# Two-block hybrid kernel on eight cores: shared chunk sums, turned V and token-major split gates

## Chip, cores and metric

The kernel runs as one program on the 8 cores of one Trainium2 chip. Each core computes 128 of the 1024 tokens (with a halo of 16 tokens in front, and the 128 keys before that) and does the recurrence of the state-space branch for all positions that its tokens depend on. No data passes between cores. The metric is the device time of the slowest core in microseconds. The profile is one execution, shown for the slowest core.

## What is computed

The reference is two blocks on a sequence of 1024 tokens of width 1024, all in float32. Cut to what matters here:

```python
# first block
h = rmsnorm(x, norm_mix_pre)
q, k, v, u, g_attn, g_ssm = split(h @ w_in)
y_attn = sliding_window_attention(q, k, v, sinks, rel_bias) @ w_attn_branch
z = gelu(s5_ssm(u, ...))                 # 32 groups of 16 channels, 64 complex states each
y_ssm = (z * sigmoid(z @ w_glu)) @ w_ssm_branch
x = x + rmsnorm((sigmoid(g_attn) * y_attn + sigmoid(g_ssm) * y_ssm) @ w_out, norm_mix_post)
x = x + rmsnorm(square(relu(rmsnorm(x, norm_mlp_pre) @ w_ff_in)) @ w_ff_out, norm_mlp_post)
# second block
p = rmsnorm(x, norm_g) @ w_in_2
u, v, z_a, x_b, b_g, c_g, z_b, x_c, z_c, g_a, g_b, g_c = split(p)
merged = sum(sigmoid(g) * (branch(...) * silu(z)) @ w_p  for the branches a, b, c)
out = rmsnorm(x + merged @ w_o, final_g)
```

## The kernel before

**Tiling.** Most products are d-major: a 128x128 block of weights is stationary, up to 144 token columns move (`wide`, L553 to L560), and a result has features on partitions and tokens in columns. The weights come as 96 panels of 16 blocks (1 MB each) through six slots of `raw`; SP issues them in order, each when the panel six before it has been used (`panel`, L461). `WORK` (L72 to L170) writes down TensorE's order by hand, and a planner gives each piece of it the next of the eight PSUM banks in turn; `begin` waits until the bank's last owner has been evicted. Signals between engines are semaphores that `filled` (TensorE done) and `freed` (evicted) wait for.

**Start.** The input of the recurrence, `u`, is computed token-major in eight strided chunks (`u_part`, L609). Both operands are split into a high and a low part in fp32r, and three products hi*hi, lo*hi, hi*lo of 512 columns are summed: 24 products a chunk. The root of the mean square of each chunk's tokens is made beside it: ScalarE squares, VectorE sums (`x_sum`), one matmul with ones (`x_sums`, `ss`, L602), one VectorE eviction a chunk (`x_mean`, L1216), and two roots by a power on GpSimd (`rsqrt`, L1543), for chunks 0 to 3 and 4 to 7. The second root stands in GpSimd's program behind the powers of the recurrence's factor up to 8.

**Window and attention.** `n0` sums the squares of the 272 window tokens by eight matmuls, and ScalarE and VectorE make the root (`root`); VectorE scales `XN` (L1248) and goes on with the state-space products `M1i` and `FXr` (L1251 to L1260), then the softmax of units 0 and 1 (L1274 to L1288), evictions, units 2 and 3, the states `V` (L413), `FXi`, and the scan over chunks (L1328 to L1372). TensorE does the queries and keys, the scores `s`, V token-major by 32 products (`vt`, L692), the transposes `ut` (L700) and `et`, the states `v`, then for each unit the transposed probabilities, a gate and the weighted sum; the kernel coefficients `kt` (L727) come behind unit 1. `y` (L763) needs the scan's `H`, and the shifted copies of `Kt`.

**Norms.** `n1` and `n3` sum the squares of an output in four pairs of matmuls, one pair behind each weight piece (`sums_follow`, L590); `n2` and `n4` are eight matmuls each (`mean_square`, L579) behind the second `fi` and the second `cx`. `stay_warm` (L562) fills TensorE's wait for `n1` and `n3`.

**Second block.** After the projections `bb`, `bz`, `au`, `az` come the gates `ga`, `gb`, `gc` (12 panels of 16 fp32 products of 128 columns), the branch products `cp`, `bp`, `ap`, and the output product `w3`, which is token-major and split in hi and lo parts: ScalarE copies half panels to `WH` (`w_high`, L1148), VectorE subtracts to `WL` (`w_low`, L1488), four half slots each. `x2` is added to it in PSUM through the identity (L862).

Of the kernel before, what the change touches and what calls it, by code (L numbers as in the profile page):

```python
# [65 lines left out]
SPLIT = [("w3", i) for i in range(4)]  # L66
# [8 lines left out]
SUMS_AFTER = {0: (0, 1), 1: (2, 3), 2: (4,), 3: (5,), 4: (6,), 5: (7,)}  # L75
# [6 lines left out]
def sums_follow(key, i):  # L82

    if i:
        work((key, 0) if i == 1 else (key + "_more", i), int(i == 1))


def sums_end(key):
    work((key + "_more", 4), 0)


for _t in range(TAU):
    work(("u", _t), 1, *((("u", 0), ("u", 1)) if _t == TAU - 1 else ()))
    for _s in SUMS_AFTER.get(_t, ()):
        work(("ss", _s))
    if _t == 1:
        work(("brow", 0))
    if _t == 5:
        work(("n0", 0))
# [5 lines left out]
work(("vt", 0), 1, ("kv", 0))  # L105
for _i in range(8):
    work(("ut", _i))
work(("s", 2), 2)
# [25 lines left out]
for _i in range(4):  # L134
    work(("wo", _i), 1, ("wo", _i))
    sums_follow("n1", _i)
sums_end("n1")
# [4 lines left out]
for _i in range(4):  # L142
# [3 lines left out]
    sums_follow("n3", _i)  # L146
sums_end("n3")
# [14 lines left out]
for _n, _c in (("bb", 2), ("bz", 2), ("au", 2), ("az", 2), ("ga", 4), ("gb", 4), ("gc", 4)):  # L162
    for _i in range(_c):
        work((_n, _i), 1, (_n, _i))
for _n in ("cp", "bp", "ap"):
    for _i in range(4):
        work((_n, _i), 1, *(((_n, _i // 2),) if _i % 2 else ()))
# [5 lines left out]

DONE, BANK, TURN, BEFORE, PANEL_END = {}, {}, {}, {}, {}
# [15 lines left out]

for _n in ("n1", "n3"):
    DONE[_n, 0] = DONE[_n + "_more", 4]

# [9 lines left out]
def hybrid_kernel(nc, io, out):  # L203
# [4 lines left out]
    with ctx:  # L208
# [17 lines left out]
        XN, SQN = at("XN", [P, KD, NKEY], 64), at("SQN", [P, KD, NKEY], 72.5)  # L226
# [3 lines left out]
        sq, sqs = at("sq", [P, 2, KD, P], 172), at("sqs", [P, 2, P], 188)  # L230
# [59 lines left out]
        GT = {n: then("G2" + n, [P, KD, OWN]) for n in "abc"}  # L290
        assert _place[0] <= 202, _place[0]
        fin = at("fin", [P, 2, W4], 118)
        M, MM = at("M", [P, KD, OWN], 72.5), at("MM", [P, 2, OWN], 90)
# [24 lines left out]
        RN = at("RN", [P, NKEY], 122.5)  # L318
        MS = at("MS", [P, NKEY], 190)
# [7 lines left out]
        def tiles(key, width):  # L327
# [17 lines left out]
        xn_sq, xn_ready = sem("xn_squared"), sem("xn_normed")  # L345
# [15 lines left out]
        NORM = {n: {s: sem(f"{n}_{s}") for s in ("o", "og", "sq", "rt", "x", "gain", "normed", "raw")}  # L361
                for n in ("win", "mix", "pre1", "mlp", "pre2", "last")}
# [4 lines left out]
        vec_ready = {n: sem(f"{n}_vec") for n in "abc"}  # L367
        m2_ready, mh_ready, ml_ready = sem("m2_ready"), sem("m2_hi"), sem("m2_lo")
# [91 lines left out]
        def _(sp):  # L460
            def panel(p):  # L461
                if PREVIOUS[p] in (PANEL["u", 0], PANEL["u", 1]):
                    sp.wait_ge(wu_lo, KW * (PREVIOUS[p] + 1))
                elif PREVIOUS[p] is not None:
# [3 lines left out]
                sp.dma_start(raw[:, SLOT[p], :], io["panels"][p]).then_inc(w_in[SLOT[p]], 16)  # L468
# [35 lines left out]
            filled(sp, ("ss", TAU - 1))  # L504
# [32 lines left out]
        def _(pe):  # L537
# [41 lines left out]
            def mean_square(key, sq_, n, ready, parts=(KD,)):  # L579

                begin(key)
                k0 = 0
                for i, m in enumerate(parts):
                    pe.wait_ge(ready, i + 1)
                    for k in range(k0, k0 + m):
                        last = mm(psum(key)[:, 0:n], ones[:], sq_[:, k, 0:n], start=(k == 0), stop=(k == KD - 1))  # L586
                    k0 += m
                end(last, key)

            def sums_follow(name, i, n, ready):  # L590

                if i == 0:
                    return
# [1235 lines left out]
```

## Time and profile before

| | us |
|---|---|
| listed runs | 516.92, 516.34, 493.6 (median 516.34) |
| the profiled execution, its own time | 493.26 |
| its span, first to last instruction, slowest core | 491.6 |
| spans of the eight cores | 488.6 to 491.6 |
| busy TensorE / VectorE / ScalarE / GpSimd | 465.9 / 204.2 / 136.1 / 120.1 |

PE is TensorE's matmuls, PEld its weight loads, DVE is VectorE, ACT ScalarE, POOL GpSimd, SP the engine that issues the DMAs. An fp32 product appears as two matmul records, an fp32r product and a transpose as one. A matmul's own duration is longer than the distance to the next, as they overlap: rates are read from the distance between starts or from the time of a whole group. The granted clock (PEclk) is a share of 2.4 GHz. A share of busy time is an average over stages with different limits, so each stage is read by itself.

### The profile page before, as it was taken

Reading aid. Unit: us, or ns where it says so; the run is one execution under the profiler, and the core shown is the slowest. Engines: PE = TensorE matmul, PEld = TensorE weight load, DVE = VectorE, ACT = ScalarE, POOL = GpSimd, SP = SyncE. Lnnn points to the kernel's source line nnn. Section 1 sums busy time; section 2 is a strip of 40 time slices with the busy share of each in tenths; the row PEclk is TensorE's granted clock in tenths of the full one; section 3 lists DMA queues with packets and bytes.
Section 4 is the critical chain, followed back from the end, with each engine's and each line's share of the span. In section 5 each row is a group of like instructions: output and inputs, shape, how many; then the busy total and the mean of one; then the engine's idle time right before and its main releaser. Section 6 shows DMA issues by size and latency. Waiting matters only on the chain.

```text
span 491.6 us, 9955 instructions; the slowest of 8 cores (488.6 to 491.6 us)
## 1 busy us (share of the span) xinstructions
PE 465.9 (95%) x3686; PEld 440.3 (90%) x3686; DVE 204.2 (42%) x309; ACT 136.1 (28%) x272; POOL 120.1 (24%) x174
## 2 busy tenths in 40 slices
PE   0999999997999999999999999999999999999995
PEld 0778898996898999899999999998979999999994
DVE  3876997989995230622222000006254110000384
ACT  4846221785472413311111011102021023010322
POOL 2468998869980100100000000000000000000000
PEclk9999999999999899999999999999999999999999
DMA  7894138204389697367799887773697998998821
GB/s 211 279 311 179 37 129 301 85 3 172 99 85 317 202 365 252 114 230 279 262 253 336 305 283 267 267 259 115 229 291 258 335 307 293 275 353 306 299 95 44
DMA packets 24705, 111.62 MB, mean 227 GB/s; under 512 B 6507, under 2 KB 10452, under 8 KB 12500
## 3 DMA queue, kind: packets, MB, share of 16 engines
q1 hardware_dynamic: 23932, 110.34, 68.0%
q10 hardware_dynamic: 728, 0.65, 0.5%
q8 instruction: 32, 0.52, 0.5%
q14 instruction: 13, 0.11, 0.1%
HBM read 108.65 MB, written 1.15 MB: 223 GB/s over the span
## 4 chain that ended last, share of the span: by engine, by line
PE 81%; DVE 11%; DMA 2%; issue 2%; ACT 1%; DVEq 0%; SPq 0%; POOLq 0%; ACTq 0%
PE acc L559 47%; PE acc L806 13%; PE acc L619 3%; PE acc L622 3%; PE acc L625 3%; DMA raw<-in_panels 2%; PE acc L586 2%; PE acc L692 1%; PE acc L826 1%; PE acc L723 1%; DVE W L1340 1%; DVE tr L1339 1%; DVE W L1336 1%; PE acc L657 1%; DVE tr L1335 1%
## 5 line engine op out<-in xcount | busy, mean ns | idle before, releaser
L559 PEld LDWEIGHTS acc<-xh,raw 128*128 128x128 f32 x1280 | 149.7, 191 | 2.0 <-issue 2.0
L559 PE MATMUL acc<-xh,raw 128*128 128x128 f32 (+1 forms) x1280 | 150.6, 280 | 0.8 <-DVE xh L1412 0.8
L806 PE MATMUL acc<-HID,raw 128*128 128x144 f32 x512 | 63.2, 286 | 0.0
L806 PEld LDWEIGHTS acc<-HID,raw 128*128 128x128 f32 x512 | 62.9, 190 | 0.0
L559 PE MATMUL acc<-XN,raw 128*128 128x144 f32 x320 | 41.1, 289 | 0.5 <-DVE V L413 0.5
L559 PEld LDWEIGHTS acc<-XN,raw 128*128 128x128 f32 x320 | 40.1, 192 | 1.3 <-issue 1.3
L1183 DVE SCALAR_TENSOR_TENSOR MS<-acc,RM 128x144 f32<-128x144 f32 x2 | 0.6, 308 | 82.3 <-ACT RM L899 82.3
L619 PE MATMUL acc<-WUH,XPH 128*128 128x512 f32 x64 | 19.9, 432 | 11.6 <-ACT WUH L929 11.6
L1543 POOL TENSOR_TENSOR rstd<-rstd,half_neg 128x1 f32<-128x1 f32 x1 | 0.6, 563 | 119.9 <-DVE rstd L1525 119.9
L1543 POOL TENSOR_TENSOR lnr<-lnr,half_neg 128x1 f32<-128x1 f32 x1 | 0.6, 577 | 107.6 <-DVE lnr L1452 107.6
L619 PEld LDWEIGHTS acc<-WUH,XPH 128*128 128x128 f32 x64 | 12.5, 201 | 15.4 <-issue 13.1
L1085 ACT ACTIVATE SQ<-acc 128x288 f32<-128x288 f32 x8 | 3.3, 410 | 77.9 <-PE acc L806 58.8
L1424 DVE TENSOR_TENSOR R<-R,RH 128x288 f32<-128x288 f32 x16 | 7.3, 458 | 38.2 <-ACT R L1109 38.0
L1509 DVE TENSOR_TENSOR M<-acc,G2c 128x256 f32<-128x256 f32 x4 | 1.7, 425 | 47.7 <-PE acc L559 47.7
L1109 ACT ACTIVATE R<-acc 128x288 f32<-128x288 f32 x16 | 6.5, 409 | 51.5 <-PE acc L559 51.5
L622 PE MATMUL acc<-WUH,XPL 128*128 128x512 f32 x64 | 18.0, 404 | 0.0
L625 PE MATMUL acc<-WUL,XPH 128*128 128x512 f32 x64 | 18.0, 404 | 0.0
L559 PE MATMUL acc<-xg,raw 128*128 128x144 f32 x128 | 17.0, 289 | 1.0 <-DVE xg L1412 0.9
L559 PEld LDWEIGHTS acc<-xg,raw 128*128 128x128 f32 x128 | 16.0, 190 | 1.7 <-issue 1.7
L1201 DVE TENSOR_REDUCE sqs<-sq 128x128 f32<-128x1024 f32 x8 | 15.8, 1988 | 1.6 <-ACT sq L911 1.6
L559 PE MATMUL acc<-MG,raw 128*128 128x144 f32 x128 | 16.2, 286 | 0.0
L559 PEld LDWEIGHTS acc<-MG,raw 128*128 128x128 f32 x128 | 15.9, 190 | 0.0
(335 smaller groups left out, 736.3 us busy)
## 6 DMA issues: line engine op xcount, KB each, us to landing
raw<-in_panels SPq DMA_DIRECT2D x94, 1024.0 KB, 6.4
xp<-in_x_strided SPq DMA_DIRECT2D x8, 512.0 KB, 11.5
XN<-in_x_window SPq DMA_DIRECT2D x1, 1088.0 KB, 9.0
raw<-in_panels SPq DMA_DIRECT2D x2, 512.0 KB, 9.1
b_scr<-brow ACTq DMA_DIRECT2D x1, 612.0 KB
xres<-in_x_window SPq DMA_DIRECT2D x1, 576.0 KB, 7.0
wst<-in_w_s SPq DMA_DIRECT2D x1, 512.0 KB, 9.9
fin<-in_final_row SPq DMA_DIRECT2D x1, 512.0 KB, 9.4
```

The source lines that it names most:

```text
L559: last = mm(tiles(key, n)[:, j, :], panel(p)[:, at_ + j * kb + k, :], x(k), start=(k == 0), stop=(k == kb - 1))
L586: last = mm(psum(key)[:, 0:n], ones[:], sq_[:, k, 0:n], start=(k == 0), stop=(k == KD - 1))
L619: mm(dst, XPH[:, t % 2, KW * h + k, :], halves(h, WUH)[:, k, :], start=(h == 0 and k == 0), stop=False)
L622: mm(dst, XPL[:, t % 2, KW * h + k, :], halves(h, WUH)[:, k, :], start=False, stop=False)
L625: last = mm(dst, XPH[:, t % 2, KW * h + k, :], halves(h, WUL)[:, k, :], start=False, stop=(h == 1 and k == KW - 1))
L657: last = mm(psum(("s", u), 2)[0:QT_ROWS, o:o + SPAN], QT[hp, j, n * QT_ROWS:(n + 1) * QT_ROWS], KT[hp, n * QT_ROWS:n * QT_ROWS + SPAN], st ...
L692: last = mm(psum(("vt", 0))[:, n * P:(n + 1) * P], XN[:, k, t0:t0 + P], panel(p)[:, KD + k, :], start=(k == 0), stop=(k == KD - 1))
L723: last = mm(psum(("v", i))[:, j * P:(j + 1) * P], ET[:, a, g2].rearrange("p r n -> p (r n)"), U[:, 2 * a + g2, :], start=True, stop=True)
L806: last = mm(tiles(("fo", i), N1)[:, j, :], panel(p)[:, k, :], HID[:, BLOCKS * h + k, :], start=(h == 0 and k == 0), stop=(h == 1 and k == ...
L1109: A(R[i % 2][:], tiles(("fi", i), N1), ACT.Relu).then_inc(evicted[BANK["fi", i]], 1)
L1201: nc.vector.reduce_sum(sqs[:, t % 2, :], sq[:, t % 2].rearrange("p k h -> p h k"), AX.X).then_inc(x_summed, 1)
L1424: link(TT(R[i % 2][:], R[i % 2][:], over_k(RH[:], 2, N1), ALU.mult))
```

## The change

The diff does these things:

- The sums of chunks 0 to 3 and of 4 to 7 go to one PSUM bank each, and one VectorE eviction takes four of them (`x_means`); `sqs` has four slots. `x_means(1)` stands ahead of `M1r`.
- The window's root is no longer made from the window's squares. The eight columns of `ssb`, which hold the roots of the chunks' tokens, are multiplied with a repeated identity (`RS`), and one product with ones spreads them over the partitions (`n0`, inside chunk 7). VectorE scales `XN` with it from PSUM.
- V is computed d-major (8 products of 272 columns, `vd`), evicted by ScalarE, and turned by four transposes behind `ut`.
- `kt` moves from behind unit 1 to behind unit 2.
- The squares of the norms are added on VectorE (`sums_so_far`, `whole_sum`) and `n1`, `n3` take three matmuls, `n2`, `n4` one.
- The gates become token-major: `x2` normalised is split once (`X2H`, `X2L`), the 12 gate panels go through the same hi/lo half slots as `w3`, and SP may reload their slots after VectorE's low part. `cp`, `bp`, `ap` become token-major with 512 columns, `M` too, and eight transposes (`mt`) turn it for `w3`.
- Only the used quarter of the `pw` panel is loaded.

```diff
-SPLIT = [("w3", i) for i in range(4)]
+SPLIT = [(name, i) for name in ("ga", "gb", "gc", "w3") for i in range(4)]
...
-SUMS_AFTER = {0: (0, 1), 1: (2, 3), 2: (4,), 3: (5,), 4: (6,), 5: (7,)}
+SUMS_AFTER = {0: (0,), 1: (1, 2, 3), 2: (4,), 3: (5,), 4: (6,), 5: (7,)}
...
 for _t in range(TAU):
+    if _t == TAU - 1:
+        work(("n0", 0))
     work(("u", _t), 1, *((("u", 0), ("u", 1)) if _t == TAU - 1 else ()))
...
-    if _t == 5:
-        work(("n0", 0))
...
-work(("vt", 0), 1, ("kv", 0))
+work(("vd", 0), 1, ("kv", 0))
 for _i in range(8):
     work(("ut", _i))
+work(("vt", 0))
...
-    if _u == 1:
+    if _u == 2:
         work(("kt", 0))
...
+                elif PREVIOUS[p] in SPLIT_NO:
+                    sp.wait_ge(w_lo, 2 * (SPLIT_NO[PREVIOUS[p]] + 1))
...
+            def mean_square(key, norm):
+                begin(key)
+                pe.wait_ge(NORM[norm]["sum"], 1)
+                end(mm(psum(key)[:, 0:N1], ones[:], SQ[:, 0, :], start=True, stop=True), key)
...
+            def mean_square_late(key, norm):
+                begin(key)
+                pe.wait_ge(NORM[norm]["sum"], 1)
+                mm(psum(key)[:, 0:N1], ones[:], SQ[:, 0, :], start=True, stop=False)
+                pe.wait_ge(NORM[norm]["sq"], 4)
+                mm(psum(key)[:, 0:N1], ones[:], SQ[:, 6, :], start=False, stop=False)
+                end(mm(psum(key)[:, 0:N1], ones[:], SQ[:, 7, :], start=False, stop=True), key)
...
                 for h in range(2):
+                    if t == TAU - 1 and h == 1:
+                        begin(("n0", 0))
+                        pe.wait_ge(rs_spread, 1)
+                        end(mm(psum(("n0", 0))[:, 0:NKEY], ones[:], RS[:], start=True, stop=True), ("n0", 0))
...
-            begin(("vt", 0))
-            for n, t0 in enumerate(VT_AT):
-                for k in range(KD):
-                    last = mm(psum(("vt", 0))[:, n * P:(n + 1) * P], XN[:, k, t0:t0 + P], panel(p)[:, KD + k, :],
-                              start=(k == 0), stop=(k == KD - 1))
-            end(last, ("vt", 0))
+            begin(("vd", 0))
+            for k in range(KD):
+                last = mm(psum(("vd", 0))[:, 0:NKEY], panel(p)[:, KD + k, :], XN[:, k, :], start=(k == 0), stop=(k == KD - 1))
+            end(last, ("vd", 0))
...
+            begin(("vt", 0))
+            freed(pe, ("vd", 0))
+            for n, t0 in enumerate(VT_AT):
+                last = nc.tensor.transpose(psum(("vt", 0))[:, n * P:(n + 1) * P], VD[:, t0:t0 + P], ident[:])
+            end(last, ("vt", 0))
...
+            def half_panel(dst, p, h, j, hi_of, lo_of, first, last_one, lo_wait=None):
+                s = half_slot(p, j)
+                pe.wait_ge(w_lo, 2 * SPLIT_NO[p] + j + 1)
+                hi, lo = (t[s][:].rearrange("p (b m) -> p b m", m=W4) for t in (WH, WL))
+                for k in range(2):
+                    x = hi_of[:, 4 * h + 2 * j + k, :]
+                    mm(dst, x, hi[:, k, :], start=first and k == 0, stop=False, skip_group_check=True)
+                    mm(dst, x, lo[:, k, :], start=False, stop=False, skip_group_check=True)
...
+            for name in ("ga", "gb", "gc"):
+                for n in range(2):
+                    begin((name, n))
+                    for h in range(2):
+                        for j in range(2):
+                            last = half_panel(psum((name, n)), PANEL[name, 2 * n + h], h, j, X2H, X2L, h == 0 and j == 0,
+                                              h == 1 and j == 1)
...
+            merged_turned(0)
...
+            merged_turned(1)
...
+            for t in range(5):
+                w_high(2 * t + 2, 0)
+                w_high(2 * t + 2, 1)
+                w_high(2 * t + 3, 0)
+                gate_out(t)
+                w_high(2 * t + 3, 1)
+            gate_out(5)
...
-            root("n0", "win", NKEY, RN)
+            dve.wait_ge(rs_ready, 2)
+            dve.wait_ge(consts_in, 32)
+            TT(RS[:].rearrange("p (h t) -> p h t", t=TAU),
+               ident[:, P - NKEY // TAU:].rearrange("p (h o) -> p h o", o=1).to_broadcast([P, NKEY // TAU, TAU]),
+               ssb[:].rearrange("p (o t) -> p o t", o=1).to_broadcast([P, NKEY // TAU, TAU]), ALU.mult).then_inc(rs_spread, 1)
+            filled(dve, ("n0", 0))
...
+            def sums_so_far(norm):
+                for i in (1, 2):
+                    dve.wait_ge(NORM[norm]["sq"], i + 1)
+                    link(TT(SQ[:, 0:2, :], SQ[:, 0:2, :], SQ[:, 2 * i:2 * i + 2, :], ALU.add))
+                TT(SQ[:, 0, :], SQ[:, 0, :], SQ[:, 1, :], ALU.add).then_inc(NORM[norm]["sum"], 1)
...
+            def whole_sum(norm):
+                dve.wait_ge(NORM[norm]["sq"], 2)
+                for m in (4, 2):
+                    link(TT(SQ[:, 0:m, :], SQ[:, 0:m, :], SQ[:, m:2 * m, :], ALU.add))
+                TT(SQ[:, 0, :], SQ[:, 0, :], SQ[:, 1, :], ALU.add).then_inc(NORM[norm]["sum"], 1)
...
```

## Rows read from the trace of the kernel before

**Rows 1.** The page, part 1: busy us, share of the span, instructions.
```profile
PE 465.9 (95%) x3686; PEld 440.3 (90%) x3686; DVE 204.2 (42%) x309; ACT 136.1 (28%) x272; POOL 120.1 (24%) x174
```

**Rows 2.** Windows: stretch, length, busy us by engine, granted clock, DMA share, GB/s.
```profile
119.60:151.40 31.80, 30.91 (x280) 28.75 (x280) 28.95 (x27) 14.18 (x19) 25.06 (x17) 0.95 0.65 132
408.60:451.50 42.90, 42.90 (x386) 42.90 (x385) 0.69 (x1) 5.89 (x13) 0.00 (x0) 1.00 0.92 308
420.00:424.00 4.00, 4.00 (x38) 4.00 (x37) 0.00 (x0) 0.38 (x1) 0.00 (x0) 1.00 1.03 203
436.00:444.00 8.00, 8.00 (x74) 8.00 (x73) 0.00 (x0) 0.77 (x2) 0.00 (x0) 1.00 1.00 348
```

**Rows 3.** The merged chain that ended last: start us, us, what.
```profile
43.28 0.91 PE acc L619 x4
...
104.50 0.69 DVE V L413
...
151.46 3.69 PE acc L763 x128
...
187.75 0.49 PE acc L598 x4
...
211.23 1.96 PE acc L586 x16
```

**Rows 4.** Waits of DVE from 80 to 152: total us, times, longest.
```profile
DVE W L1328 <- DVE FXi L1323: 0.8, 1, 0.8
```

**Rows 5.** Timeline from 28 to 92: start us, us, instructions, [idle before <-releaser].
```profile
28.59 1.05 POOL L1543 TENSOR_TENSOR ssb<-ssb,half_neg 128x4 f32<-128x4 f32 x1 [1.93 <-DVE ssb L1218]
...
49.49 2.29 DVE L1240 TENSOR_TENSOR M1r<-Bbr,Ar 128x2048 f32<-128x2048 f32 x1
51.66 3.91 PE L586 MATMUL acc<-SQN,ones 128*128 128x272 f32 x16
52.01 2.25 POOL L1604 TENSOR_TENSOR PWr<-PWr 128x16 f32<-128x16 f32 x1
54.22 0.21 POOL L1605 TENSOR_TENSOR ct<-PWx 128x16 f32<-128x16 f32 x1
56.57 1.21 DVE L1207 TENSOR_TENSOR XPL<-xp,XPH 128x1024 fp32r<-128x1024 f32 x1
59.88 3.73 DVE L1248 SCALAR_TENSOR_TENSOR XN<-XN,vec,RN 128x272 f32<-128x272 f32 x8
63.53 2.42 DVE L1251 TENSOR_TENSOR M1i<-Bbi,Ar 128x2048 f32<-128x2048 f32 x1
64.19 2.66 POOL L1543 TENSOR_TENSOR ssb<-ssb,half_neg 128x4 f32<-128x4 f32 x1 [0.39 <-POOL PWx L1611]
...
80.73 0.99 DVE L1274 SCALAR_TENSOR_TENSOR prob<-acc,bias 72x800 f32<-72x800 f32 x1 [2.62 <-PE acc L657]
81.08 7.41 PE L692 MATMUL acc<-raw,XN 128*128 128x128 f32 x64
88.33 3.66 PE L700 MATMUL acc<-ident,UT 128*128 128x128 f32 x32
```

**Rows 6.** Timeline at the kernel coefficients.
```profile
119.91 0.42 PE L736 MATMUL acc<-FXr,BBr 128*32 128x128 f32 x8 [2.57 <-DVE FXi L1323]
```

**Rows 7.** Timeline behind `n1`: residual on DVE, squares on ACT.
```profile
205.25 0.76 DVE L1417 TENSOR_TENSOR x<-O,xres 128x576 f32<-128x576 f32 x1
...
207.63 0.68 ACT L1099 ACTIVATE SQ<-x 128x576 f32<-128x576 f32 x1 [0.84 <-DVE x L1417]
```

**Rows 8.** Lines L1153 and L1493: instructions, ns min/median/max, first and last start.
```profile
L1153 ACT ACTIVATE WH<-raw x8: 1040/1046/1061, 460.6 to 480.5; 128x1024 fp32r<-128x1024 f32 x8
...
L1493 DVE TENSOR_TENSOR WL<-raw,WH x8: 1218/1219/1226, 467.3 to 481.9; 128x1024 fp32r<-128x1024 f32 x8
```

**Rows 9.** Timeline of the second block.
```profile
356.07 7.03 PE L826 MATMUL acc<-raw,xh 128*128 128x512 f32 x16
...
472.94 1.95 PE L862 MATMUL acc<-ident,x 128*128 128x128 f32 x16
```

More of the change, by code:

```diff
@@ L161 @@
 work(("sg", 0))
-for _n, _c in (("bb", 2), ("bz", 2), ("au", 2), ("az", 2), ("ga", 4), ("gb", 4), ("gc", 4)):
-    for _i in range(_c):
+for _n in ("bb", "bz", "au", "az"):
+    for _i in range(2):
         work((_n, _i), 1, (_n, _i))
+for _n in ("ga", "gb", "gc"):
+    for _i in range(2):
+        work((_n + "_part", _i), 0, (_n, 2 * _i))
+        work((_n, _i), 1, (_n, 2 * _i + 1))
 for _n in ("cp", "bp", "ap"):
-    for _i in range(4):
-        work((_n, _i), 1, *(((_n, _i // 2),) if _i % 2 else ()))
+    for _i in range(2):
+        work((_n, _i), 1, (_n, _i))
+for _i in range(2):
+    work(("mt", _i))
 for _i in range(2):
@@ L170 @@
     work(("w3", _i), 1, ("w3", 2 * _i + 1))
+SUM_KEY = {t: ("ss", t // 4) if t % 4 == 0 else ("ss_more", t) for t in range(TAU)}
 DONE, BANK, TURN, BEFORE, PANEL_END = {}, {}, {}, {}, {}
@@ L851, in _ @@
             end(last, ("sg", 0))
-            for name, n in (("bb", 2), ("bz", 2), ("au", 2), ("az", 2), ("ga", 4), ("gb", 4), ("gc", 4)):
-                project(name, n, False)
+            for name in ("bb", "bz", "au", "az"):
+                project(name, 2, False)
+            def half_panel(dst, p, h, j, hi_of, lo_of, first, last_one, lo_wait=None):
[6 more added lines that the diff above has]
+                    mm(dst, x, lo[:, k, :], start=False, stop=False, skip_group_check=True)
+                if lo_wait is not None:
+                    pe.wait_ge(lo_wait, 2 * h + j + 1)
+                for k in range(2):
+                    last = mm(dst, lo_of[:, 4 * h + 2 * j + k, :], hi[:, k, :], start=False, stop=last_one and k == 1,
+                              skip_group_check=True)
+                if j == 0:
+                    last.then_inc(w_half, 1)
+                return last
@@ L854, in _ @@
             for n, v in (("c", PY), ("b", CV), ("a", UA)):
                 pe.wait_ge(vec_ready[n], 1)
-                for i in range(4):
-                    wide((n + "p", i), PANEL[n + "p", i // 2], 8 * (i % 2), KW, OWN, rows(v, 0, OWN))
+                for m in range(2):
+                    p = PANEL[n + "p", m]
+                    begin((n + "p", m))
+                    panel_in(pe, p)
+                    for k in range(KW):
+                        last = mm(psum((n + "p", m)), v[:, k, :], panel(p, KW)[:, k, :], start=(k == 0), stop=(k == KW - 1))
+                    end(last, (n + "p", m))
@@ L859, in _, with merged_turned @@
+            def merged_turned(m):
+                begin(("mt", m))
+                pe.wait_ge(m2_ready, m + 1)
+                for k in range(4):
+                    f = slice((4 * m + k) * P, (4 * m + k + 1) * P)
+                    last = nc.tensor.transpose(psum(("mt", m))[:, k * P:(k + 1) * P], M[:, f], ident[:])
+                end(last, ("mt", m))
+            merged_turned(0)
             for n in range(2):
@@ L994, in _ @@
                   ).then_inc(evicted[BANK["ut", i]], 1)
+            filled(act, ("vt", 0))
+            A(VT[:].rearrange("p n d -> p (n d)"), psum(("vt", 0)), ACT.Copy).then_inc(evicted[BANK["vt", 0]], 1)
             def gate(i):
@@ L1227, in _ @@
             x_sum(3)
-            for t in range(4):
-                x_mean(t)
+            x_means(0)
             x_low(3)
             x_sum(4)
-            x_mean(4)
             for t in range(4, TAU):
@@ L1588, in _ @@
             link(TT(T1, T1, T2, ALU.add))
-            for t in range(4):
-                freed(pool, ("ss", t))
+            freed(pool, ("ss", 0))
             rsqrt(ssb[:, 0:4], 4, rs_ready)
```

241 lines of the change are left out of this document (114 added, 127 removed).

## The prediction

> **What bounds the kernel now.** I read the page first, then the windows by stage, the merged chain of waits, the waits of VectorE, and last the timelines of the places that the diff touches.
>
> The page has TensorE busy for 465.9 of 491.6 us [rows 1]. The reader should not conclude that every matmul saved is time saved. In the gates of the second block it holds: from 408.6 to 451.5 TensorE is busy without a gap at a granted clock of 1.00, and VectorE works 0.69 us in all that time [rows 2]. In the first block it doesn't. VectorE starts the softmax at 80.73, after 2.62 us of waiting for the scores [rows 5], and from there to `y` at 151.46 [rows 3] the longest it waits for anything is 0.8 us, for its own result [rows 4]. TensorE's work between 80.7 and 151.4 lies beside a full VectorE, and what is saved there is waited out before `y`. The chunk sums in one bank save TensorE a few short waits ahead of that and are costed at nothing for the reason of step (1) below.
>
> The sum is made against the profiled execution, 493.26 us (span 491.6). Of the listed runs one is 493.6 and two lie 23 us above, so their median is 516.34; my numbers are on the level of the profiled one.
>
> **Norm sums.** A pair of matmuls of the sums after `wo` or `fo` costs 0.49 [rows 3]. Of four pairs, two stood between weight matmuls; the third ran in the time of the last square, and the last is left as it is. So 2 x 0.49 go at `n1` and the same at `n3`: 1.96. `n2` and `n4` are 1.96 each for eight matmuls [rows 3]; one is left, 0.25: 2 x 1.71 = 3.4. Together **-5.4**. The new additions are costed at nothing. For `n2` the squares end at 208.31 [rows 7]; additions of 576, 288 and 144 columns are about 0.76 (its row [rows 7]), 0.5 and 0.3, with hand-overs 1.9, so the sum stands at 210.2, and TensorE comes for it at 211.23 less its issue [rows 3]. That leaves under 1 us of cover; past it every us stalls `fi`.
>
> **Gates.** Twelve panels cost 42.9 now [rows 2]. They become 24 half panels of six 512-column products. Four such products take 0.91 in the chunk stage [rows 3], 0.227 each, so 24 x 6 x 0.227 = 32.7. For each half panel ScalarE copies (1.05) and VectorE subtracts (1.22) [rows 8]; both are below the 1.36 that TensorE needs, and four half slots let them overlap. SP now waits for VectorE's low parts before it reloads a slot, and with it every later load in its queue and `fin`; the low part of a panel is done before TensorE reads it, so slots come free earlier. The split of `x2` is one more copy and one more subtraction of that size, some 40 us ahead of the gates, beside the projections. Demand rises to 1.05 MB in 2.8 us, 374 GB/s, while the saturated queue gave 348 (3.0 us a panel) and, around the broadcast of `fin`, 203 [rows 2]. Six slots of lead pay 0.2 us a panel for twelve panels, with little left. I add 1.0 for the start of the feed and late panels (0 to 8, below). Gates: 33.7, **-9.2**.
>
> Of the same products the Trainium skill (TensorE: Matmul & The Clock Gate, Back-to-back issue gap) says that a stream with 512 columns sustains about 131 ns each. By it the gates would be 18.9 and the whole sum 13.8 lower; the rows of this kernel show 227, and they decide.
>
> **Branch products.** Eight 512-column fp32 products take 7.03, so 24 take 21.1, where 451.5 [rows 2] to 472.94 [rows 9] is 21.4 now: **-0.3**. **Tail.** `M` now has tokens on its rows, so eight transposes come in, 32 of which take 3.66 [rows 5]: **+0.9**. The copies and low parts behind them fit under the x2 matmuls of 1.95 [rows 9], as now.
>
> **First block up to `y`.** Here the edits save TensorE time: the mean squares of `n0` (3.91 to about 0.5, a saving of 3.4), V (7.41 to 3.91, the same 272-column form, plus 4 transposes of 0.11; 3.0) [rows 5] and the stall of 2.57 in front of `kt` [rows 6]. I cost them at nothing, because VectorE carries this stretch. What it has to do comes later, in four steps.
>
> (1) `x_means(1)` takes one eviction for chunks 4 to 7 and stands ahead of `M1r`. The last sum comes behind `u(5)`, where the old mean squares start at 51.66 [rows 5]; so `M1r` starts near 51.7 instead of 49.49 [rows 5], and the low part of chunk 7 (1.21) ends at 60.0 instead of 57.8. TensorE starts `u(7)` at about 56.8, since `u(6)` (24 x 0.227) now begins at 51.4 without `n0` in front, and after its first four products (0.9) stalls 2.4 for the low part.
>
> (2) VectorE then waits for the second root on GpSimd. It began at 64.19, because an operation that takes 0.21 alone takes 2.25 beside one of VectorE's products [rows 5]. With `M1r` 2.2 later, GpSimd gets about seven small ones done first; four or five still fall under VectorE, and I put the root at 61.3, of 1.05 (first root; 2.66 is the second, under VectorE's products [rows 5]), so ready at 62.4. Bounds: 60.0, when VectorE could first use it, and 66.85, as now.
>
> (3) The product over identity 0.45, `n0` 0.5, eight scalings 3.73 [rows 5] and hand-overs 0.65 end at 67.7 instead of 63.53. From there to the softmax VectorE has 80.73 - 2.62 - 63.53 = 14.6 us of work [rows 5]: 82.3 instead of 80.73, **+1.6** (0 with the early root, where the scores hold it at 80.73; +6 with the late one). All of it reaches `y`. Queued behind the new waits are `XN`, so the queries, and the whole softmax.
>
> (4) TensorE now idles in `u(7)`, in front of `vt`, whose bank is that of the first `ut`, which ScalarE evicts only behind the exponentials of the second softmax (an estimate of 4 us), and in front of `y` (nearly 4: 9.0 saved, 1.6 later and the 0.6 of today, less the 7.5 of the other two). After the 2.57 in front of `kt` the stretch from 119.6 to 151.4 shows a granted 0.95 [rows 2], that is, 3.2 of 31.8 us at the lower level of 1.2 GHz, at a cost of 1.6. One such fall on the path I take as **+1.4** (0 to 3.2).
>
> `kt` one unit later is evicted near 131, where VectorE asks for it at 131.2 + 1.6: a cover of about 2 us, and past it each us would reach `y`.
>
> Sum: -5.4 - 9.2 - 0.3 + 0.9 + 1.6 + 1.4 = -11.0, so **482** us.
>
> **The rivals.**
> A. The first block's savings arrive: 3.4 + 3.0 + 2.6 = 9.0 gained instead of 3.0 lost: 470. For it: TensorE's share [rows 1], and the chain that runs over TensorE up to 104.50 [rows 3]. Against it: VectorE's missing waits [rows 4]. 0.12.
> B. The panels bound the gates: at the 308 GB/s of that stretch [rows 2] a panel is 3.4 us, twelve 40.9, which is 7.2 more than my 33.7: 489. For it: a DMA share of 1.00 and the dip to 203. Against it: slots free earlier, and this stretch's 308 was asked for by TensorE, not the limit. 0.13.
> C. The root stays at 66.85 and the clock falls twice: +6 and +3.2 instead of 3.0: 488. For it: the root's 2.66 under VectorE. Against: VectorE stands still while it waits for it. 0.12.
> D. Slower than before: the feed of the half panels doesn't overlap, because each slot is refilled only behind TensorE. Copy, low part and a hand-over of 0.2 in a row are 2.47, 24 of them 59.3, 25.6 above mine: 508. It decides from 1.86 us a half panel, where the 11.0 are gone. Against it: copies and low parts of 1.05 and 1.22 run beside each other in the last product already, and there are four slots. 0.05.
>
> **How the numbers follow.** My own case has 0.58 and 478 to 486. Two per cent, about what a measurement of this kernel can tell from no change, is 483.4 on this level. Some seven tenths of my case lie below it: 0.41, with A 0.53 faster. The rest of mine, B and C are 0.42 the same; D is 0.05 slower. The range from 474 to 490 leaves out A and D, 0.17.
>
> **What would show it.** Right: gates of 33 to 35 us with TensorE full; `n2` and `n4` of one matmul without a wait; a stall in `u(7)` that ends with GpSimd's root; VectorE's softmax starting at 81 to 84; idle TensorE of 2 to 5 us before `y`, at 152 to 156. Wrong: `y` before 148 (A); ScalarE's copies waiting for panels in the gates (B); TensorE waiting for low parts at each half panel (D); a wait at `n2` or `n4`.

## The result and the profile after

| | us |
|---|---|
| changed kernel, first comparison | 502.64 median (502.47 to 502.92) |
| kernel before, first comparison | 516.92, 516.34, 493.6, 492.0 |
| ratio given for it (over the 493.6 and 492.0 alone) | 1.0202, interval 1.0161 to 1.0242 |
| changed kernel / before, second comparison (`after_again`) | 488.48 / 493.86, ratio 0.9892, interval 0.9873 to 0.9910 |
| forecast | 482, range 474 to 490 |

The first number can't be understood without one remark: on some occasions cores run some 160 us of an execution at a granted clock of 0.81, those of the kernel before too, and in the first comparison the changed kernel had it in every execution. In `after_again` neither kernel had it, so that row tells what the edits do: 5.4 us gained, 1.1 per cent, half of the 11.0 forecast.

The page of the changed kernel, from the first comparison: busy TensorE, and the granted clock in 40 slices of 12.5 us.

```profile
PE 472.7 (94%) x3204; PEld 424.6 (85%) x3204; DVE 234.3 (47%) x329; ACT 157.5 (31%) x289; POOL 119.1 (24%) x174
...
PEclk9999988768888878888999999999999999999998
```

Where [rows 1] have 3686 matmuls there are 3204, and yet TensorE is busy longer, 472.7 instead of 465.9 us. The clock row says why: from the sixth slice to the nineteenth it is below full. Two of the eight cores, 4 and 5, are spared. The windows of core 1 and of core 4 (columns as in [rows 2]):

```profile
core 1: us, PE busy (x) PEld busy (x) DVE busy (x) ACT busy (x) POOL busy (x), PEclk, DMA share, GB/s
56.00:70.00 14.00, 9.91 (x37) 7.38 (x36) 8.08 (x13) 2.53 (x4) 12.53 (x27) 0.76 0.00 0
76.00:236.00 160.00, 156.18 (x1155) 146.17 (x1155) 91.69 (x127) 62.28 (x142) 64.67 (x61) 0.79 0.50 167
236.00:470.00 234.00, 231.65 (x1688) 213.82 (x1687) 75.20 (x132) 54.70 (x91) 1.77 (x2) 1.00 0.82 277
...
core 4: us, PE busy (x) PEld busy (x) DVE busy (x) ACT busy (x) POOL busy (x), PEclk, DMA share, GB/s
56.00:70.00 14.00, 10.98 (x62) 9.13 (x61) 10.27 (x15) 2.54 (x4) 12.68 (x23) 1.00 0.18 62
76.00:236.00 160.00, 148.70 (x1293) 139.50 (x1292) 96.67 (x136) 63.60 (x146) 64.16 (x60) 0.97 0.57 184
236.00:470.00 234.00, 232.01 (x1611) 207.70 (x1610) 84.37 (x140) 62.05 (x98) 1.68 (x2) 1.00 0.81 277
...
406.30:439.67 33.37, 33.05 (x146) 26.92 (x146) 26.39 (x23) 25.60 (x28) 0.00 (x0) 1.00 1.00 330
```

In the same 160 us core 4 issues 1293 matmuls and core 1 only 1155. Core 4 spans 480.5 us, core 1 500.9. So core 4 is the one to read the steps from. Its last row is the gates: 33.37 us with TensorE full, against 42.90 [rows 2]; 33.7 was forecast. On other cores they take longer, as the section on the miss shows.

The timeline of core 4 at the places of the steps (columns as in [rows 5]):

```profile
51.31 0.16 DVE L1258 TENSOR_SCALAR ssb<-acc 128x4 f32<-128x4 f32 x1 [3.36 <-PE acc L597]
...
56.23 2.46 POOL L1676 TENSOR_TENSOR PWx<-PWx,PWr 128x64 f32<-128x64 f32 x1
...
58.42 1.35 DVE L1247 TENSOR_TENSOR XPL<-xp,XPH 128x1024 fp32r<-128x1024 f32 x1
...
59.92 1.17 PE L619 MATMUL acc<-WUH,XPL 128*128 128x512 f32 x4 [2.24 <-DVE XPL L1247]
...
60.92 1.04 POOL L1614 TENSOR_TENSOR ssb<-ssb,half_neg 128x4 f32<-128x4 f32 x1 [0.20 <-POOL PWx L1681]
...
62.13 0.51 DVE L1284 TENSOR_TENSOR RS<-ident,ssb 128x272 f32<-128x272 f32 x1 [2.36 <-POOL ssb L1614]
...
63.66 3.36 DVE L1291 SCALAR_TENSOR_TENSOR XN<-XN,vec,acc 128x272 f32<-128x272 f32 x8 [1.02 <-PE acc L613]
...
82.00 0.99 DVE L1320 SCALAR_TENSOR_TENSOR prob<-acc,bias 72x800 f32<-72x800 f32 x1 [0.39 <-DVE FXr L1306]
...
155.82 0.41 PE L760 MATMUL acc<-Lm,U 128*18 128x128 f32 x8 [3.53 <-DVE H L1418]
...
210.13 2.35 DVE L1475 TENSOR_TENSOR SQ<-SQ 128x576 f32<-128x576 f32 x2 [0.88 <-ACT SQ L1124]
212.58 0.31 DVE L1476 TENSOR_TENSOR SQ<-SQ 128x144 f32<-128x144 f32 x1
213.04 0.48 PE L580 MATMUL acc<-SQ,ones 128*128 128x144 f32 x2
```

The low part of chunk 7, the stall of 2.24, the root at 60.92 (61.3 was forecast), `XN` done at 67.0 (67.7) and the softmax at 82.00 (82.3) stand within a microsecond of where the working put them. (The working started from core 5 of the kernel before, where the softmax begins at 80.73. On core 4 of the kernel before it begins at 79.41, so like with like the shift is 2.6 and not 1.6.) `n2` is one product in two records, 0.48, without a wait, where [rows 3] have 1.96. But `y` comes at 155.82, at the late end of the 152 to 156 given. On the same core of the kernel before it comes at 150.14.

For the sum, the start of each step was read from the timeline on each of the eight cores; these are medians over the eight, in us. "Rest" runs from the end of `y` to the end of the span.

| | softmax | first V copy | `y` starts | `y` ends | rest | slowest span |
|---|---|---|---|---|---|---|
| before (its profiled execution) | 80.4 | 102.7 | 150.8 | 155.0 | 336.5 | 491.6 |
| `second_only` | 80.0 | 102.3 | 150.8 | 154.4 | 323.1 | 480.7 |
| `n0_only` | 83.0 | 105.1 | 153.8 | 157.6 | 336.9 | 495.3 |
| `after_old_n0` | 81.0 | 103.6 | 152.9 | 156.9 | 322.7 | 484.6 |
| `after_old_v` | 83.0 | 105.1 | 153.8 | 159.7 | 322.9 | 486.1 |
| `after_again` | 83.0 | 107.5 | 156.8 | 161.5 | 322.0 | 487.2 |
| `warm_u7` | 82.8 | 107.2 | 156.5 | 161.8 | 322.7 | 486.7 |
| `early_after` | 77.6 | 101.3 | 149.9 | 153.8 | 322.1 | 478.4 |
| `early_root` | 77.2 | 99.6 | 148.3 | 151.9 | 323.0 | 477.0 |

### The profile page after: what moved, and what is told of

Its sections match the earlier page's. It is cut to its first block, busy times and chain, and to the rows that moved or that the text cites. A ratio compares the mean times of both kernels' runs of the same rounds, so it can differ in the third digit from the quotient of the medians.

```text
span 500.9 us, 9061 instructions; the slowest of 8 cores (480.5 to 500.9 us)
## 1 busy us (share of the span) xinstructions
PE 472.7 (94%) x3204; PEld 424.6 (85%) x3204; DVE 234.3 (47%) x329; ACT 157.5 (31%) x289; POOL 119.1 (24%) x174
## 4 chain that ended last, share of the span: by engine, by line
PE 78%; POOL 6%; DMA 5%; ACT 3%; DVE 3%; issue 3%; SPq 0%; POOLq 0%; DVEq 0%; ACTq 0%
PE acc L556 43%; PE acc L802 13%; DMA raw<-in_panels 5%; PE acc L884 4%; PE acc L720 2%; PE acc L862 1%; PE acc L857 1%; PE acc L821 1%; PE acc L858 1%; PE acc L651 1%; PE acc L709 1%; PE acc L564 1%; PE acc L685 1%; PE acc L642 1%; PE acc L760 1%
## 5 line engine op out<-in xcount | busy, mean ns | idle before, releaser
L556 PEld LDWEIGHTS acc<-xh,raw 128*128 128x128 f32 x896 | 109.0, 194 | 1.0 <-issue 0.9
L556 PE MATMUL acc<-xh,raw 128*128 128x144 f32 (+1 forms) x896 | 109.7, 286 | 0.1
L556 PE MATMUL acc<-XN,raw 128*128 128x144 f32 x320 | 47.8, 318 | 0.0
L556 PEld LDWEIGHTS acc<-XN,raw 128*128 128x128 f32 x320 | 46.6, 218 | 0.9 <-issue 0.8
L1553 DVE TENSOR_TENSOR WL<-raw,WH 128x1024 fp32r<-128x1024 f32 x32 | 38.0, 1223 | 6.8 <-ACT WH L1173 6.0
L1173 ACT ACTIVATE WH<-raw 128x1024 fp32r<-128x1024 f32 x32 | 33.0, 1054 | 24.0 <-DMA raw<-in_panels 20.7
L857 PE MATMUL acc<-WH,X2H 128*128 128x512 f32 x48 | 19.2, 401 | 0.9 <-DVE WL L1553 0.9
L556 PE MATMUL acc<-MG,raw 128*128 128x144 f32 x128 | 19.1, 322 | 0.0
L556 PEld LDWEIGHTS acc<-MG,raw 128*128 128x128 f32 x128 | 19.0, 222 | 0.0
L858 PE MATMUL acc<-WL,X2H 128*128 128x512 f32 x48 | 18.7, 390 | 0.0
```

The lines of the kernel that those rows point to most:

```text
L556: last = mm(tiles(key, n)[:, j, :], panel(p)[:, at_ + j * kb + k, :], x(k), start=(k == 0), stop=(k == kb - 1))
L857: mm(dst, x, hi[:, k, :], start=first and k == 0, stop=False, skip_group_check=True)
L858: mm(dst, x, lo[:, k, :], start=False, stop=False, skip_group_check=True)
L1173: A(WH[half_slot(p, j)][:], raw[:, SLOT[p], j * HALF:(j + 1) * HALF], ACT.Copy).then_inc(w_hi, 1)
L1553: TT(WL[s][:], raw[:, SLOT[p], j * HALF:(j + 1) * HALF], WH[s][:].bitcast(f32), ALU.subtract).then_inc(w_lo, 1)
```

## Experiments

The first theory was that the idle in chunk 7 (2.24 and 0.79 us on core 4) brings the 0.81. Its rivals: another idle time does, or the edits don't.

**`warm_u7`: the idle in chunk 7 filled.**

```diff
+                def fill(n):
+                    for i in range(n):
+                        mm(psum(("n0", 0)), XPH[:, t % 2, i % KW, :], halves(0, WUH)[:, i % KW, :], start=True, stop=True)
...
                 for h in range(2):
                     if t == TAU - 1 and h == 1:
-                        begin(("n0", 0))
+                        fill(4)
                         pe.wait_ge(rs_spread, 1)
...
+                    if t == TAU - 1 and h == 0:
+                        fill(10)
                     pe.wait_ge(x_lo, t + 1)
```

> The changed kernel with 14 products into an unused bank inside chunk 7: ten of 512 columns where TensorE waits for chunk 7's low part, four where it waits for the spread root; nothing else differs, and the result is the same. In the changed kernel's profile TensorE idles 2.2 and 0.8 us there, and from about 76 to 238 us of the span six of eight cores show a granted clock of 0.81, which the kernel before doesn't show. Theory 1 (the idle in chunk 7 brings the 0.81): no 0.81 in the profile, time 480 to 486 us. Theory 2 (a later idle, in front of vt at 88 to 94, brings or keeps it): 0.81 still there, 498 to 505 us. Theory 3 (the 0.81 comes by chance, whatever the kernel): 0.81 in some executions and not in others, times at both 482 and 502.

488.7 us and no 0.81, as theory 1 said. But `after_again`, below, does without the filling as well, so this tells nothing on the 0.81. It tells something else: the same stretch on the slowest core of each, first of `warm_u7`, then of the unaltered kernel.

```profile
58.00:72.00 14.00, 12.21 (x72) 10.37 (x71) 8.50 (x13) 2.94 (x5) 12.40 (x27) 1.00 0.27 80
```

```profile
58.00:72.00 14.00, 11.28 (x38) 8.81 (x39) 7.98 (x13) 2.53 (x4) 12.39 (x27) 0.63 0.00 0
```

With the products the clock in chunk 7 stays at 1.00 on all eight cores, instead of falling to a mean of 0.63 on this one, and the time is the same, 488.7 beside 488.48: TensorE's idle and slow products there are not on the path. The softmax comes when VectorE does, either way (82.8 and 83.0).

**`after_old_n0`, `second_only`, `n0_only`: the change in parts.** They are made of hunks of the diff as they stand. `after_old_n0` is the changed kernel without the edit of the chunk sums and the window root; `second_only` is the kernel before with the norm sums and the second block alone; `n0_only` is the kernel before with the edit of the sums and the root alone. The core of the edit that `n0_only` has and `after_old_n0` lacks is

```diff
                 if t + 2 == TAU:
+                    x_means(1)
                     dve.wait_ge(pow_ready, 1)
...
-            root("n0", "win", NKEY, RN)
+            dve.wait_ge(rs_ready, 2)
...
+            filled(dve, ("n0", 0))
```

> The changed kernel with the edit of the chunk sums and the window root undone: one bank and one eviction a chunk, the root from eight matmuls over the window's squares behind chunk 5, VectorE's M1r where it was. V d-major, kt behind unit 2, norms and gates stay changed. Theory 1 (the idle in chunk 7 brings the 0.81): no 0.81, 478 to 484 us, since the first block loses 0 to 2 us less than forecast. Theory 2 (the idle in front of vt): 0.81 still there, 498 to 503 us. Theory 3 (chance): both levels among its executions.

> The kernel before with only the norm sums on VectorE, the token-major gates and branch products, and the shorter pw load: the first block up to y is as before. By the forecast's terms -5.4 - 9.2 - 0.3 + 0.9 = -14.0 against 492 to 493.5 of the kernel before, so 478 to 480 us. Theories 1 and 2: no 0.81 (its cause is left out), 478 to 482. Theory 3 (chance), or gates that are themselves the cause: 0.81 in as many executions as in the changed kernel, 498 or more.

> The kernel before with only the edit of the chunk sums and the window root (one bank, x_means, RS, n0 inside chunk 7); V, kt, norms and gates are as before. Theory 1 (the idle in chunk 7 brings the 0.81): 0.81 from about 76 us on, and 510 to 517 us in nearly every execution. Theory 2 (idle in front of vt, which this one doesn't have): no 0.81, 492 to 496 us, the forecast's +1.6 of a later softmax in it. Theory 3 (chance): both levels, as in the kernel before.

Measured against 493.65: 486.17 (0.9846, 0.9826 to 0.9865), 482.36 (0.9759, 0.9738 to 0.9781) and 497.54 (1.0073, 1.0053 to 1.0094). So the second block and the norms give 11.3 where 14.0 was forecast (482.36 instead of 478 to 480), the edit of the root costs 3.9, and V with `kt` costs 3.8 (486.17 less 482.36). Theory 1 gets no support: `n0_only` has the idle in chunk 7 and its profile has no 0.81.

**`after_again`: the changed kernel, unaltered.**

> The changed kernel itself, unaltered, beside the others. In the first four runs none of the partial versions showed the granted clock of 0.81, not even n0_only, whose instructions up to 76 us of the span are the changed kernel's. Theory 1 (the idle in chunk 7 of this kernel brings the 0.81): 0.81 from about 76 us on again, 501 to 504 us in nearly every execution. Theory 3 (the 0.81 doesn't come from the edits, and the first comparison only happened to have it): no 0.81, and the time is the sum of the parts that were measured against 493.65: second_only -11.3, n0_only +3.9, V and kt +3.8 (after_old_n0 486.17 less second_only 482.36), that is 490, between 488 and 492 us.

488.48, where the parts add to 490; no 0.81. So the idle in chunk 7 is not enough to bring it; as a sufficient cause theory 1 has fallen. The waits of TensorE on its slowest core, from 50 to 165 us, and the timeline of VectorE where the states come out:

```profile
PE acc L760 <- DVE H L1418: 3.5, 1, 3.5
PE acc L698 <- ACT U L1016: 3.0, 1, 3.0
PE acc L619 <- DVE XPL L1247: 2.3, 1, 2.3
PE acc L613 <- DVE RS L1284: 1.5, 1, 1.5
```

```profile
107.55 1.48 DVE L407 COPY V<-acc 64x512 f32<-64x512 f32 x2 [0.61 <-PE acc L720]
109.34 1.48 DVE L407 COPY V<-acc 64x512 f32<-64x512 f32 x2 [0.31 <-PE acc L720]
111.12 1.48 DVE L407 COPY V<-acc 64x512 f32<-64x512 f32 x2 [0.30 <-PE acc L720]
```

VectorE waits here for TensorE, which the forecast had excluded for this stretch. `vt` (L698) waits 3.0 for its bank, and behind it the scores (L651) and the transposes `et` (L709) run at a granted 0.5, the level of 1.2 GHz, up to 104:

```profile
95.86 0.63 PE L698 MATMUL acc<-ident,VD 128*128 128x128 f32 x4 [2.96 <-ACT U L1016]
96.41 3.47 PE L651 MATMUL acc<-KT,QT 64*72 64x200 f32 x16
...
100.72 1.06 PE L709 MATMUL acc<-ident,M1i 128*128 128x128 f32 x4
...
105.06 0.60 PE L709 MATMUL acc<-ident,M1i 128*128 128x128 f32 x4
105.50 7.31 PE L720 MATMUL acc<-U,ET 128*128 128x128 f32 x64
```

Four transposes take 1.06 at that level and 0.60 at 2.4 GHz. So `et` and `v` are late, and over the eight cores the first V copy comes at 107.5; in `n0_only`, whose softmax starts as late, it comes at 105.1.

**`after_old_v`: V as before, all else changed.**

```diff
-            for k in range(KD):
-                last = mm(psum(("vd", 0))[:, 0:NKEY], panel(p)[:, KD + k, :], XN[:, k, :], start=(k == 0), stop=(k == KD - 1))
...
+            for n, t0 in enumerate(VT_AT):
+                for k in range(KD):
+                    last = mm(psum(("vt", 0))[:, n * P:(n + 1) * P], XN[:, k, t0:t0 + P], panel(p)[:, KD + k, :],
+                              start=(k == 0), stop=(k == KD - 1))
...
-            for n, t0 in enumerate(VT_AT):
-                last = nc.tensor.transpose(psum(("vt", 0))[:, n * P:(n + 1) * P], VD[:, t0:t0 + P], ident[:])
```

> The changed kernel with V as before (32 products token-major in front of the transposes ut), all other edits kept. after_old_n0 and warm_u7 both show the lower clock level of 0.5 for some 10 us at 95 to 105 on every core, behind the idle in front of vt; second_only, which has the old V, doesn't. If the idle in front of vt is what costs V and kt their +3.8: no 0.5 at 95 to 105, and 485 to 487 us, the sum of second_only 482.36 and n0_only's +3.9. If the cost is kt's place: 488 to 491. Theory 1 of the 0.81 (idle in chunk 7, which is still here): 498 or more.

486.45: V d-major costs 2.0 us, although it takes TensorE less work, 3.9 and four transposes against 7.41 [rows 5]. No 0.5 shows at 95 to 105 on seven of eight cores. With the softmax at 83.0 in both, the first V copy comes at 105.1 instead of 107.5. Core 5 of this run can be laid beside core 2 of `after_again` above, as TensorE begins V at 84.82 on both:

```profile
96.42 2.40 PE L649 MATMUL acc<-KT,QT 64*72 64x200 f32 x16 [0.70 <-ACT U L1011]
...
102.49 7.38 PE L715 MATMUL acc<-U,ET 128*128 128x128 f32 x64
```

The scores begin at 96.42 here and at 96.41 there. So on this pair the wait in front of `vt` uses up what the cheaper V saves and costs nothing beyond that; from the scores to the states `v` it is 6.1 us here and 9.1 there, and that difference is the lower level. In this order `kt`'s place is worth next to nothing (486.45 against 482.36 + 3.9).

**`early_root`: the root brought forward, on `second_only`.** The cut shows the lines of the new order against the changed kernel: GpSimd, VectorE, TensorE.

```diff
+            freed(pool, ("ss", 1))
+            rsqrt(ssb[:, 4:8], 4, rs_ready)
             for n in (1, 2, 4):
                 more_powers(PWr, PWi, slice(n + 1, 2 * n + 1), slice(1, n + 1), slice(n, n + 1), n)
-            freed(pool, ("ss", 1))
-            rsqrt(ssb[:, 4:8], 4, rs_ready)
...
             link(TT(M1r[:], over_tc(Bbr[:]), down_r, ALU.mult))
+            x_means(1)
+            x_low(TAU - 1)
+            dve.wait_ge(rs_ready, 2)
+            TT(RS[:].rearrange("p (h t) -> p h t", t=TAU),
...
             link(TT(mft[:], over_tc(Bbi[:]), down_i, ALU.mult))
+            filled(dve, ("n0", 0))
...
             TT(M1r[:], M1r[:], mft[:], ALU.subtract).then_inc(m1r_ready, 1)
...
-                    if t == TAU - 1 and h == 1:
+                    if t == TAU - 2 and h == 1:
                         begin(("n0", 0))
```

> second_only plus the chunk sums and the spread root, but with the root brought forward: GpSimd makes it ahead of the powers up to 8, VectorE does one product of M1r, x_means(1), the low part of chunk 7, RS, one more product, then XN, and n0 stands in chunk 6. V and kt as before. If the forecast's step was right that VectorE carries the stretch and that the late root costs the 3.9 us of n0_only, the softmax starts at 77 to 79 instead of 82, TensorE doesn't wait in chunk 7, and the time is 479 to 482 us, against 482.36 of second_only. If GpSimd, which then makes its powers later, or the scan on it becomes the bound: 483 to 487.

478.72, ratio 0.9695 (0.9679 to 0.9711): the fastest version, 3.6 under `second_only`. Its timeline:

```profile
52.23 1.04 POOL L1606 TENSOR_TENSOR ssb<-ssb,half_neg 128x4 f32<-128x4 f32 x1 [0.21 <-POOL PWx L1701]
...
53.60 0.45 DVE L1274 TENSOR_TENSOR RS<-ident,ssb 128x272 f32<-128x272 f32 x1
...
56.52 3.36 DVE L1282 SCALAR_TENSOR_TENSOR XN<-XN,vec,acc 128x272 f32<-128x272 f32 x8 [0.24 <-DVE mft L1277]
...
77.32 0.99 DVE L1312 SCALAR_TENSOR_TENSOR prob<-acc,bias 72x800 f32<-72x800 f32 x1 [0.45 <-PE acc L649]
```

The root is ready at 53.3 instead of 62.0, VectorE's longest wait from 50 us to the softmax is 0.52, TensorE doesn't wait in chunk 7, and the softmax starts at 77.3. The edit that cost 3.9 gains 3.6 in this order.

**`early_after`: the same order in the changed kernel, V and `kt` included.**

> The changed kernel with the same early root: norms, gates, V d-major and kt behind unit 2 as in the change, only the order around the root differs. If the late root costs 3.9 us and V with kt 3.8: 484 to 486 us, early_root's time plus 3.8, with the lower clock level of 0.5 at 95 to 105 still there. If the two only cost together (the softmax late and TensorE idle in front of vt): 480 to 482. Theory 1 of the 0.81 (the idle in chunk 7, which is gone here): no 0.81.

480.94 (0.9748, 0.9718 to 0.9778), and 481.98 in a repeat (`early_after_c`). V with `kt` cost 2.2 here, against `early_root`, where 3.8 was expected if the costs add; with the root early, the two cost less but not nothing.

**`gates_only`, `norms_only`, `early_kt`: single parts,** the first two as hunks of the diff on the kernel before, the third `early_root` with `kt` moved:

```diff
-    if _u == 1:
+    if _u == 2:
         work(("kt", 0))
```

> The kernel before with only the second block's part: token-major gates and branch products, the split of x2, the eight transposes, the shorter pw load. The forecast's terms are -9.2 - 0.3 + 0.9 = -8.6. second_only's trace has the gates at 34.9 instead of 33.7 us, with 1.3 of waits for the low parts; by that -7.7. So 485 to 486 us against 493.7. If the gates were limited by their feed (rival D), or if the saving in second_only came from elsewhere: 490 or more.

> The kernel before with only the squares of the norms added on VectorE. The forecast's term is -5.4, so 488 to 489 us. If TensorE waits for the added squares at n1 to n4 (the cover of under 1 us that the forecast left for them is gone): 490 to 494.

> early_root with kt behind unit 2 instead of unit 1. early_root's trace shows the lower clock level of 0.5 at 110 to 115 on every core, behind the wait in front of kt. If that wait costs time: 476 to 478 us instead of 478.7. If VectorE carries the stretch up to y, as the forecast says, it is the same, 478 to 479.5, and the idle time moves in front of y.

The kernel before took 516.27 here, and pairs of cores had the 0.81 in most executions of all kernels; the medians were 508.96, 508.57 and 503.65. So they are read from cores whose mean clock is above 0.98. `gates_only`: profiled at 487.14 with all eight such, rest 327.2, so 9.3 gained behind `y` on the middle core (8.6 forecast); the time is above the 485 to 486 expected. `norms_only`: 483.5 to 486.8 on six cores, rest 331.8, so 4.7 gained (5.4 forecast). `early_kt`: 480.96 in its one such execution, above the 476 to 479.5 expected and 2.2 above `early_root`; the wait in front of `kt` becomes one in front of `y` (6.1 us on core 1), and `y`, behind it at the lower level, takes 6.2 us instead of 3.7 and ends at 154.9 instead of 151.9. So in the early order `kt`'s place alone accounts for as much as V and `kt` together in `early_after`; it is a single execution on another chip, and what V costs there is not separated.

**`after_third`, and three parts again: the 0.81.**

> The changed kernel, unaltered, a third time, for the granted clock of 0.81 alone. after_again didn't show it (488.48 us). If the edits bring it now and then: 0.81 in some of these executions, at about 502 us, and none in those of the kernel before. If it belongs to the occasion and not to the edits: either none in both kernels (488 to 489 against 493 to 494), or in both, at 502 and 516.

503.15, beside those 516.27 of the kernel before. The cores of `after_third`, and then of `norms_only`, which was profiled beside it and has the first block of the kernel before:

```profile
core 0: 496.1 us, clock 0.930
core 1: 499.0 us, clock 0.929
core 2: 496.5 us, clock 0.935
...
core 7: 498.6 us, clock 0.931
```

```profile
core 1: 486.5 us, clock 0.988
core 2: 503.1 us, clock 0.936
core 3: 503.3 us, clock 0.939
core 4: 486.4 us, clock 0.992
```

So it belongs to the occasion in the first place: it comes to kernels without any of the first-block edits, and a core that has it spans 17 us more in `norms_only` and 17 to 26 more in the other kernels of that comparison. The comparisons ran on different chips: this one on chip 8, where it is frequent, those above on chips 13 and 5, where no profile has it. No run tells the chip from the moment, so "occasion" stands for either. What differs is how many cores have it. Of the eleven executions of the kernel before in that comparison two had none and none had it on all eight; all six of the changed kernel had it on all eight.

> n0_only again, beside the kernel before. If the kernel before shows 510 to 518 us here in most executions, the 0.81 is to be had, and: theory 1 (the idle in chunk 7 brings it to all cores): mean clocks of 0.92 to 0.935 on all eight cores in nearly every execution, 515 to 520 us. Theory 5 (the idle doesn't matter; which cores have it is the occasion's): one or two pairs of cores, some executions without, as in the kernel before. If the kernel before stays at 494, 497 us as in the first run and nothing is told apart.

> The changed kernel with 14 products in the idle time of chunk 7 again (into an unused bank, the result is the same). If the 0.81 is to be had: theory 1 gives some cores or pairs without it and executions down to 488 us; theory 5 all eight cores, 501 to 505 us, as the changed kernel. Otherwise 488 to 489 us.

These, `after_old_n0_b`, `n0_only_c` and `warm_u7_c` were to tell whether the idle in chunk 7 spreads it. They ran on chips 14 and 15, where the kernel before had it in one of 23 executions, and `n0_only`, on one pair, in one of 17: 498.07 and 498.53 for `n0_only`, 488.55 and 489.31 for `warm_u7`, 485.04 for `after_old_n0`, as the first time. That the idle spreads the 0.81 is therefore not shown and not excluded.

## Why the prediction missed

The 482 was too low by 6.5 against 488.48, which lies inside the range, and by 20.6 against the 502.64 of the first comparison, which lies outside it. Two things failed: step (4), which priced the idle of TensorE in the first block, and the choice of the level, 493.26, for a kernel whose listed runs stood mostly at 516.

**Behind `y`: as forecast on the middle core, 1.5 short on the slowest.** -14.0 was the sum. By the medians the rest falls from 336.5 to 322.0, 14.5. From the slowest core before (core 5) to the slowest of `after_again` (core 2) it falls from 336.6 to 324.1, 12.5. On core 4 of the first profile the gates took 33.37 (33.7 forecast), by the rate of 0.227 a product, and not less. Branch products with the transposes: from 439.67 to the first output product at 463.12 on core 4 it is 23.5, against 23.2 before (from 451.5 [rows 2] to 474.65); +0.6 was forecast. Norms: 4.7 instead of 5.4. The gates are not the same on all cores. In `after_again`, core 2 and then core 5 (columns as in [rows 2]), and two lines of its page, which is that of core 2:

```profile
410.09:446.15 36.06, 34.30 (x148) 26.49 (x147) 26.57 (x23) 25.36 (x28) 0.00 (x0) 1.00 0.98 312
406.96:440.32 33.36, 33.04 (x147) 26.96 (x146) 26.39 (x23) 25.64 (x28) 0.00 (x0) 1.00 0.99 326
...
L1173 ACT ACTIVATE WH<-raw 128x1024 fp32r<-128x1024 f32 x32 | 33.0, 1054 | 24.6 <-DMA raw<-in_panels 21.3
...
L857 PE MATMUL acc<-WH,X2H 128*128 128x512 f32 x48 | 19.4, 403 | 1.8 <-DVE WL L1553 1.6
```

At a granted 1.00 on both, the gates take 36.06 on the slowest core and 33.36 on core 5; over the eight the median is 34.0. Inside the gates ScalarE's copies on core 2 wait four times for panels, 5.2 us in all, and TensorE waits 1.6 for low parts (0.3 on core 5). That is the sign that the prediction gave for rival B: by size it has fallen (36.06 is far from 40.9), but with late panels the gates of the slowest core are 2.7 us longer, where the forecast had 1.0 in all for the start and late panels. No run changed the feed by itself, so why the panels are late on some cores is not shown. Rival D has fallen: 33.4 to 36.1 is far from 59.3.

**Steps (1) to (3), the late root: mechanism right, size short.** The absolute times agree within a microsecond on core 4, in part by luck, as that core began earlier than the one the forecast was read from. Over eight cores the softmax moves from 80.4 to 83.0, so +2.6 where the forecast had +1.6, and `n0_only` costs 3.9 in all. Rival C's root at 66.85 has fallen (61.96). That its 488 and B's 489 lie beside 488.48 is no support for either account; of C, the two falls of the clock came true.

**Step (4) is the one that failed.** It named the idle in front of `vt` and in front of `y` and took one fall of the clock, +1.4, because a VectorE without waits would carry the stretch to `y`. That premise came from rows of the kernel before, in which TensorE had no idle in front of `vt`. It does not survive the edit: the idle is followed by scores and `et` at the lower level, and VectorE waits for the states `v`. From softmax to first V copy it is 24.4 us instead of 22.3. `after_old_v` prices V with all that at 2.0 us. The idle in front of `y` brings a second fall: on the slowest core `y` takes 6.2 us instead of 3.6. By the medians the end of `y` moves by 6.5 (155.0 to 161.5), where 3.0 had been forecast: 2.6 up to the softmax and 3.9, instead of 1.4, behind it. What "costed at nothing" stood on, a full engine beside it, was itself fed by the engine that the edit made idle.

**The sum was made on one core.** The time is that of the slowest of eight. In the second comparison the slowest span lies 0.6 to 1.9 us above the median of the eight in the executions of the kernel before, and 2.3 to 3.7 in the four of the changed kernel. The stretches at the lower level and the late panels of the gates both differ from core to core; the forecast had no term for that. Read on the slowest core of each, before and in `after_again`, the account of the profiled executions closes: the end of `y` moves by +8.0 (155.1 to 163.1; 3.0 forecast) and the rest by -12.5 (-14.0 forecast), together -4.5, from 491.64 to 487.19. So 5.0 of the 6.5 arose in front of `y` and 1.5 behind it. (Between the times it is -5.4.)

**The 0.81 was not in the forecast.** It costs the changed kernel 14.2 to 14.7 us (502.64 and 503.15 against 488.48). The prediction took its level from the profiled execution at 493.26, while two of its three listed runs lay at 516; it named that distance and made no case of it.

Rival A has fallen by the same experiments: the TensorE time saved in the first block never arrived (the scores begin at 96.4 with either V).

## What to carry to other kernels

An operation that is "hidden" under a full engine is hidden only as long as what feeds that engine stays on time: after an edit that makes the feeder idle, recount the feeder at its lower clock, not at the rate of the old trace. Where a new wait hangs on a short operation of a slow engine, move that operation ahead of the work queued there before judging the edit: the same edit cost 3.9 us with the root behind GpSimd's powers and gained 3.6 with it in front. On eight cores, forecast the slowest one, with a term for stretches that only some cores suffer: here the same gates took 33.4 us on one core and 36.1 on another.

## Hardware behaviour that was not expected

**A granted clock of 0.81, neither 1.2 nor 2.4 GHz.** In the traces kept it begins at 71 to 76 us, while the queries and keys are computed, and ends at 232 to 236, while TensorE stays as busy behind it as before (231.65 of 234 us on core 1 at 1.00). It comes by pairs of cores (2 and 3 of `norms_only`) or on all eight, depends on the occasion, and a core with it spans 17 to 26 us more. Seven other executions on record (one of `warm_u7`, `second_only`, `n0_only`, `norms_only` and of the changed kernel in the first comparison, two of the kernel before) show cores at a mean clock of 0.82 to 0.88 over the whole span, up to 568 us; no trace of one was kept, so what they ran at is not known.

The Trainium skill (TensorE: Matmul & The Clock Gate, Seeing it yourself) tells of a current limiter that sets a whole die to 13/16 of the clock once three of its cores run dense products, and holds it as long as the load lasts. The level agrees with these rows (0.81). The rest does not agree: a pair of cores had it while the other six were at 0.99, it ended in the middle of the load, and most executions with eight dense cores had none.

**A short root waits for VectorE's products.** A GpSimd operation on 64 columns takes 0.32 us while VectorE stands still (at 44.58 on core 4 of the changed kernel's first profile) and 2.46 beside one of VectorE's 2048-column products (at 56.23). So the place of a short operation in GpSimd's program is worth microseconds, and the more so, the more VectorE does.
